# Seven moves in the order of a two-block transformer kernel's instructions

**Trace summary.** One profiled execution on the slowest core, in us unless ns is written; L12 is line 12 of the kernel. 1 busy time (PEld: TensorE's weight loads), 2 busy tenths in 40 slices (PEclk: granted clock), 3 DMA queues, 4 the chain that ended last, 5 costly groups with the idle time before them and its releaser, 6 DMA issues.

```text
span 1437.0 us, 23114 instructions
## 1 busy us (share of the span) xinstructions
PE 1389.0 (97%) x9540; PEld 1274.6 (89%) x9540; DVE 933.9 (65%) x1297; ACT 676.2 (47%) x984; POOL 224.7 (16%) x192
## 2 busy tenths in 40 slices
PE   7998999999999999999998999899999999999998
PEld 6998999999889899999997799899998888898887
DVE  5577656666765866666666767556668865656665
ACT  5545543344557445344346545344446553444443
POOL 2002211111320112111131300411112410110000
PEclk9999999999999999999999999999999997999999
DMA  8722355555573134775555254455554521255552
GB/s 222 222 88 89 99 196 176 183 195 180 152 193 111 60 118 147 240 228 185 176 182 163 96 175 148 152 171 176 192 195 145 165 93 41 89 176 176 185 204 79
DMA packets 164772, 225.01 MB, mean 157 GB/s; under 512 B 19081, under 2 KB 137865, under 8 KB 164668
## 3 DMA queue, kind: packets, MB, share of 16 engines
q1 hardware_dynamic: 164668, 223.55, 47.5%
HBM read 222.44 MB, written 1.09 MB: 156 GB/s over the span
## 4 chain that ended last, share of the span: by engine, by line
PE 38%; DVE 5%; issue 3%; ACT 2%; POOL 2%; DVEq 0%; ACTq 0%; POOLq 0%
PE ps L2554 6%; PE ps L2547 4%; PE ps L2549 4%; PE ps L2548 4%; PE ps L2556 3%; PE ps L2539 3%; PE ps L2540 3%; PE ps L2541 3%; PE ps L3217 1%; DVE w_lo L1503 1%; ACT w_hi L835 1%; POOL Pb L700 1%; DVE xT L1540 1%; PE ps L3226 1%; POOL hrs L734 1%
## 5 line engine op out<-in xcount | busy, mean ns | idle before, releaser
L1503 DVE TENSOR_TENSOR w_lo<-raw,w_hi 128x2048 fp32r<-128x2048 f32 (+4 forms) x206 | 470.4, 2298 | 222.3 <-ACT w_hi L835 219.7
L835 ACT ACTIVATE w_hi<-raw 128x2048 fp32r<-128x2048 f32 (+4 forms) x206 | 383.5, 1878 | 86.6 <-PE ps L2549 33.0
L2554 PE MATMUL ps<-xT,w_hi 128*128 128x512 f32 x976 | 346.1, 398 | 0.0
L2556 PE MATMUL ps<-xT,w_lo 128*128 128x256 f32 x976 | 274.0, 281 | 0.0
L2547 PE MATMUL ps<-xT,w_hi 128*128 128x256 f32 x768 | 225.7, 294 | 2.5 <-DVE xT L1923 1.8
L2554 PEld LDWEIGHTS ps<-xT,w_hi 128*128 128x128 f32 x976 | 183.4, 188 | 43.6
L2549 PE MATMUL ps<-xT,w_lo 128*128 128x256 f32 x768 | 217.9, 284 | 0.0
L2548 PE MATMUL ps<-xT,w_hi 128*128 128x256 f32 x768 | 217.9, 284 | 0.0
L2547 PE MATMUL ps<-hT,w_hi 128*128 128x256 f32 x640 | 182.4, 285 | 3.0 <-DVE w_lo L1503 2.2
L2556 PEld LDWEIGHTS ps<-xT,w_lo 128*128 128x128 f32 x976 | 184.4, 189 | 0.5
L2548 PE MATMUL ps<-hT,w_hi 128*128 128x256 f32 x640 | 181.8, 284 | 0.0
(11 more groups left out here) (344 smaller groups left out, 2280.1 us busy)
## 6 DMA issues: line engine op xcount, KB each, us to landing
raw<-in_w_up_dram SPq DMA_DIRECT2D x54, 1024.0 KB, 5.4
raw<-in_w_down_dram SPq DMA_DIRECT2D x54, 1024.0 KB, 6.0
raw<-in_w_gate_dram SPq DMA_DIRECT2D x22, 1024.0 KB, 5.4
raw<-in_w_in_dram SPq DMA_DIRECT2D x14, 1024.0 KB, 5.5
raw<-in_a_w_in_dram SPq DMA_DIRECT2D x10, 1024.0 KB, 5.2
raw<-in_w_o_dram SPq DMA_DIRECT2D x8, 1024.0 KB, 5.1
raw<-in_w_ple_gate_dram SPq DMA_DIRECT2D x8, 1024.0 KB, 4.9
raw<-in_w_out_dram SPq DMA_DIRECT2D x8, 1024.0 KB, 4.9
```

The costliest lines, as they stand in the source:

```text
L835: nc.scalar.activation(w_hi[:, p % RH, 0:piece_width(p)], raw[:, p % RR, 0:piece_width(p)], ACT.Copy).then_inc(E["hi_ready"], 1)
L1503: nc.vector.tensor_tensor(w_lo[:, p % RH, 0:w], raw[:, p % RR, 0:w], w_hi[:, p % RH, 0:w].bitcast(F32), ALU.subtract).then_inc(E["lo_ready ...
L2554: nc.tensor.matmul(bank[:, :].rearrange("p (w s) -> p w s", w=2), w[0][:, kk, c], x(slice(0, 2), k), start=start, stop=False, skip_group_c ...
L2556: return nc.tensor.matmul(bank[:, 0:S], w[1][:, kk, c], x(0, k), start=False, stop=stop, skip_group_check=True)
```

**Starting point.**

- median of 3 runs: 1442.91 us (1435.72 to 1446.65)
- the profiled execution's own time: 1438.75 us
- its span: 1437.0 us
- busy: TensorE / its weight loads: 97% / 89%
- busy: DVE / ACT / GpSimd: 65% / 47% / 16%
- share of the chain that ended last, TensorE: 38%
- granted TensorE clock, mean: 0.989
- block 2's memory products begin: about 768 us
- first mixing / its MLP: from about 800 us / about 895 us
- last layer's attention: about 1130 to 1245 us
- last DVE eviction (0.75 us) begins: 1432.48 us

**Task.**

```python
def second_block(x, mem, ...):
    mem_h = rmsnorm(mem, mem_norm)
    for layer in range(DEPTH):
        h = rmsnorm(x, mix_norm[layer])
        mkv = (mem_h @ mem_w_kv[layer]).reshape(b, m, 2, MEM_HEADS, HEAD_DIM)
        ...
        if layer < N_A:
            z = h @ a_w_in[layer]
            y_tok = short_conv_mixer(z[..., :3 * CONV_CH], a_conv_w[layer])
        else:
            z = h @ b_w_in[j]
            y_tok = nsa_mixer(...)   # three branches: compressed, selected, window
        y_mem = memory_attention(q_mem, mem_k, mem_v, mem_q_gain[layer])
        x = x + jnp.concatenate([y_tok, y_mem], axis=-1) @ w_out[layer]
        hm = rmsnorm(x, mlp_norm[layer])
        x = x + jnp.square(jax.nn.relu(hm @ w_up[layer])) @ w_down[layer]
        ...
```

**Patch.** Seven things are put in other places, and no arithmetic is changed. (1) ACT does a small copy as soon as GpSimd's first instruction is done, so its function table is loaded there. (2) The third memory piece (the first of layer 1's memory product) is split by ACT behind the second sigmoid of block 1's end and by DVE behind the fourth gate, and no longer behind all of them. (3) TensorE's wait for the nine turned rows stands behind the first mixing product, no longer ahead of it; blocks 2 and 3 of its input are made by ACT and DVE inside the eviction of the memory product. (4) In the first MLP of block 2 the statistics follow the second up block's two halves (before: the first half), and the spreading stands inside the third up block (before: right behind the second); ACT and DVE split one more piece, the first down piece, ahead of the loop. (5) The compressed branch's scores are done for one token half, and for the other a few steps later. (6) Turned outputs 0 and 2 stand behind the next head's scores and the output rows, no longer ahead of them, and the compressed values of step 20 behind the output rows. (7) The last down piece is handed over in three parts (before: two), and so is the store.

```diff
@@ -456,7 +456,7 @@
             s_done l_done e_done pt_done pte_done o_done o_evac
-            tok0_done ix_s ix_r ix_a m_ready tm_ready sb_z sb_a sb_l sb_s sb_nl sb_e
+            rows_done ix_s ix_r ix_a m_ready tm_ready sb_z sb_a sb_l sb_s sb_nl sb_e
             mem_in gn_in w2_in fn fn_ev hn_sq hn_r kn_ready v_ready qn_ready conv_y kd_ready flat_ready fhi flo
@@ -676,10 +676,11 @@
             load(FIRST[("w_out", 1)], len(PIECES))
-            for t in range(NT):
-                sp.wait_ge(E["out_ready"], t + 1)
-                sp.dma_start(out[t * P:t * P + P, :], xs[:, t, :]).then_inc(E["out_done"], 16)
-            sp.wait_ge(E["out_done"], 32)
+            for i, (t, c) in enumerate(((0, slice(0, D)), (1, slice(0, 512)), (1, slice(512, D)))):
+                sp.wait_ge(E["out_ready"], i + 1)
+                sp.dma_start(out[t * P:t * P + P, c], xs[:, t, c]).then_inc(E["out_done"], 16)
+            sp.wait_ge(E["out_done"], 48)
 
@@ -1136,7 +1137,7 @@
                     if c == 0 and not gated:
-                        split_upto(ups[0] + RH)
+                        split_upto(ups[0] + RH + (name == ("mlp", 0)))
                     if c == 0 and gated:
@@ -1177,6 +1178,9 @@
 
+            act.wait_ge(E["g_chain"], 1)
+            nc.scalar.activation(early[:, :], expo[:, 0:1], ACT.Copy)
             act.wait_ge(E["col_in"], 16)
@@ -1231,6 +1235,8 @@
                     nc.scalar.activation(two, two, ACT.Sigmoid).then_inc(E["sg_out"], 1)
+                    if q == 1 and l == DEPTH - 1:
+                        split_upto(p + 4 + RH)
                     if q:
@@ -1459,10 +1465,23 @@
             turned(5)
-            wide_evac(("mem_kv", 1), 2 * MEM_W, mkv[1], mrs)
+            def two_more():
+                for d in (2, 3):
+                    act.wait_ge(E["h_v"], KD * NORM["mix", 0] + d + 1)
+                    rounded(("mix", 0), ("mix", 0), d)
+            wide_evac(("mem_kv", 1), 2 * MEM_W, mkv[1], mrs, two_more)
             for j in range(6, 9):
                 turned(j)
-            prepared(("mix", 0), range(2, KD))
+            for d in range(4, KD):
+                act.wait_ge(E["h_v"], KD * NORM["mix", 0] + d + 1)
+                rounded(("mix", 0), ("mix", 0), d)
+                if d % 2:
+                    squared(("mix", 0), d - 3)
+                    squared(("mix", 0), d - 2)
+            squared(("mix", 0), KD - 2)
+            squared(("mix", 0), KD - 1)
             for l in range(DEPTH):
@@ -2061,6 +2080,8 @@
                 gates(3)
+                if not use:
+                    split_upto(last_piece(stage) + 1 + RH)
                 rests(1)
@@ -2456,8 +2477,13 @@
                 rest(GAIN["mix", 0], ("mix", 0), d)
-            wide_evac(("mem_kv", 1), 2 * MEM_W, mkv[1], mrs)
-            for d in range(2, KD):
+            def two_more():
+                for d in (2, 3):
+                    rest(GAIN["mix", 0], ("mix", 0), d)
+            wide_evac(("mem_kv", 1), 2 * MEM_W, mkv[1], mrs, after_=two_more)
+            for d in range(4, KD):
                 rest(GAIN["mix", 0], ("mix", 0), d)
@@ -2498,15 +2524,15 @@
             for t in range(NT):
-                if t == 0:
-                    dve.wait_ge(E["tok0_done"], 1)
-                else:
-                    dve.wait_ge(E["piece_used"], len(PIECES))
+                dve.wait_ge(E["rows_done"], t + 1)
                 for c in range(2):
+                    if t and c:
+                        dve.wait_ge(E["piece_used"], len(PIECES))
                     x = xs[:, t, 512 * c:512 * c + 512]
                                                        op1=ALU.add)
-                i.then_inc(E["out_ready"], 1)
+                    if t or c:
+                        i.then_inc(E["out_ready"], 1)
 
@@ -2648,7 +2674,8 @@
                                           False, kk == 1)
-                    i.then_inc(E["tok0_done" if t == 0 else "piece_used"], 1)
+                        if t or c:
+                            i.then_inc(E["piece_used" if t and c else "rows_done"], 1)
 
@@ -2739,7 +2766,9 @@
                                     i = by_weights(PS[bank_of(name, c) + which], j, x, k, ws, k, j * P, k == 0, k == KD - 1)
-                                if c == 1 and j == 0 and not gated:
+                                    if name == ("mlp", 0) and c == 2 and j == 0 and k == 4:
+                                        along(name)
+                                if c == 1 and j == (name == ("mlp", 0)) and not gated:
                                     stats(name)
@@ -2747,8 +2776,6 @@
                                 along(name)
-                        if c == 1 and not gated and name in SPREAD:
-                            along(name)
                     n["F"] += 1
@@ -3257,6 +3284,15 @@
 
+                def compressed_scores(t):
+                    for a in range(0, NSA_H, 2):
+                        c = (t * NSA_H + a) * 16
+                        m = nc.tensor.matmul(PS[1][:, c:c + 32], q8[:, a // 2, t * P:t * P + P],
+                                             kcT[:, a // HPG, :, :], start=True, stop=True)
+                    if t:
+                        m.then_inc(E["cs_done"], 1)
                 def compressed(i):
@@ -3289,12 +3325,7 @@
                         pe.wait_ge(E["kct_ready"], 1)
-                        for t in range(NT):
-                            for a in range(0, NSA_H, 2):
-                                c = (t * NSA_H + a) * 16
-                                m = nc.tensor.matmul(PS[1][:, c:c + 32], q8[:, a // 2, t * P:t * P + P],
-                                                     kcT[:, a // HPG, :, :], start=True, stop=True)
-                        m.then_inc(E["cs_done"], 1)
+                        compressed_scores(0)
                     if i in (16, 17):
@@ -3343,16 +3374,24 @@
                 for i in range(MEM_H, NL):
-                    if i in (6, 19, 23):
-                        pe.wait_ge(E["o_evac"], G0 + {6: GROUP_OUT[0], 19: COMP_OUT[0], 23: COMP_OUT[2]}[i])
-                        turned_pair({6: 6, 19: 0, 23: 2}[i])
+                    if i == 6:
+                        pe.wait_ge(E["o_evac"], G0 + GROUP_OUT[0])
+                        turned_pair(6)
                     if i + 1 < NL:
                         scores(i + 1)
-                    compressed(i)
+                    if i != 20:
+                        compressed(i)
                     if i >= ROWS_2:
                         out_rows(*BESIDE_2[i - ROWS_2])
+                    if i in (19, 23):
+                        pe.wait_ge(E["o_evac"], G0 + COMP_OUT[0 if i == 19 else 2])
+                        turned_pair(0 if i == 19 else 2)
+                    if i == 20:
+                        compressed(i)
                     transposes(i)
                     values(i - 1)
+                    if i == 14:
+                        compressed_scores(1)
                 values(NL - 1)
@@ -3368,6 +3407,7 @@
                 wide_product(("mq", 0), MEM_W, ("mix", 0))
+                pe.wait_ge(E["fn_ev"], 9)
                 p, x = FIRST["conv", 0], ring(("mix", 0))
@@ -3537,7 +3577,6 @@
                 turn(j)
-            pe.wait_ge(E["fn_ev"], 9)
             for l in range(DEPTH):
```

**Forecast.** TensorE, busy 97% of the span, was taken to set the time; the moves' gains sum to 18 us, less 3 us of new waits, so 15 us off 1442.9: 1428 us, range 1417 to 1439.

**After the run.** New time over old: 0.9887, so faster.

The changed kernel took 1422.05 us (median of 6 runs, 1420.93 to 1425.19) against 1439.59 us before (6 runs, 1433.58 to 1446.65). The ratio is 0.9887, with a 95% interval of 0.9857 to 0.9917. The profiled execution took 1421.39 us, its span is 1419.3 us (1437.0 before): 17.7 us to account for.

A forecast was written before the change was run, and what follows sets the result against it.

The forecast's parts named there:

- the start: Start of the kernel: ACT's 1.28 us table load, put ahead of first residual and rounding, costs nothing; about 1 us gained.
- the memory piece: Last piece of the memory product, split earlier: 3.5 of 4.5 us gained from a 2.8 us wait and lost clock.
- the first mixing product: First mixing product, started without the turned rows: may give 1 us, since DVE is full there.
- the attention: Last layer's attention: clock 0.72 over 36 us loses 10.1 us; splitting scores and hiding turned outputs regains half, 6 us.
- The first MLP of block 2: First MLP of block 2: waits of 2.6 and 2.2 us plus 1.7 us of clock make 6.5; 5.5 us counted.
- new waits: Whole kernel: 3 us of the 18 us summed gains expected back as new waits.
- The tail: End of the kernel: one of two last evictions comes off, 1 us gained.
- The strongest way to the other side: Last attention: slow clock stays, delayed turned outputs make the compressed product wait, some 7 us lost; 1446 us.

**Why the prediction was right in its total and wrong in four of its terms.**

The forecast was 1428 us, with 1417 to 1439 as its range, and 15 us off; measured were 1422.05 us, 17.5 us less than before, ratio 0.9887 (0.9857 to 0.9917). The main cause is TensorE's granted clock in the last layer's attention. It was 0.72 over 36 us before and is 1.00 now, and this stage gained 11.5 of the 17.7 us between the two profiled spans. With the two moves of this stage undone, and all others kept, the kernel took 1435.07 us. It is no matter of one profile: the mean clock was 0.9965 over the six runs of the changed kernel and 0.988 over 30 runs of the kernel before, which is some 12 us of TensorE time over the whole execution.

That the total came out so near is in part luck: the terms for the start, the memory piece and the first mixing product, 5.5 us together, gave 0.2 us, and the attention gave 5.5 us more than its 6.

- **The attention, said to give back half of its lost clock, 6 us: the mechanism was right, the size was too small.** All of it came back, 11.5 us with the waits. The compressed scores are 24 products of 32 columns, each with a full load of 128x128 weights. In one block they began at 1182.0 us, and the clock fell while they ran: it was 1.00 to 1183.5 us and 0.50 from 1184 to 1197 us, though TensorE's record, in which busy time is modelled, shows no idle time from 1170 to 1197 us. Split in two halves with output rows, transposes and values between them, and with nothing else changed, the kernel before took 1433.02 us (ratio 0.9953, 0.9924 to 0.9982) and the clock was 1.00 from 1176 to 1200 us. The second stretch follows a wait: with the turned outputs put back ahead of the scores, TensorE stood still for 1.3 us, and the clock behind it was 0.57 over 12 us, in the profiled run, the slowest of four. So it was in the kernel before: a wait of 1.6 us, then 0.53 over 7 us. That the wait causes it is the likely reading; in the other three runs the mean clock stayed at 0.998. By the Trainium skill (TensorE: Matmul & The Clock Gate, Part 1: The HAM clock gate) the default state is throttled, and activity releases the throttle. Here the clock fell with TensorE's record busy for all of the 14 us ahead, so busy time as the profile shows it did not tell whether the clock would hold. How much each of the two moves gives by itself in the changed kernel is not settled: undone singly they gave 1425.6 us (the scores) and 1425.6 us (the outputs), four runs each with ratios of 0.9892 and 0.9886, which can't be told from the changed kernel's. The table under this list has the stage's time in each profiled run.
- **The first MLP of block 2, 5.5 us: right.** The stage that holds it gained 4.7 us. The waits of 2.6 us (statistics on GpSimd's sum) and 2.2 us (first down piece on its low half) are gone, 1.5 us of new waits are there (0.8 us for the hidden low part and 0.7 us for a piece's low half), and the clock went from 0.93 to 1.00 over 24 us. With these moves alone put back the kernel took 1430.71 us (ratio 0.9921), the two waits were 2.6 and 2.2 us again, and in the profiled run the stage took 6.2 us more than in the changed kernel.
- **The memory piece, 3.5 us: wrong.** The wait of 2.8 us for the piece went and one of 2.4 us came, for the sums of the last norm of block 1. The split now stands ahead of the work that feeds those sums. On DVE the piece's 2.28 us pushed the last addition back by 2.45 us (774.66 to 777.11 us), and then GpSimd's last sum ran from 780.41 to 783.29 us, 2.88 us, where it took 0.73 us before. The clock of the stretch was 0.86 over 12 us before and after. From the first turned row to the first mixing's memory scores the stage took 60.0 us before and 59.7 us after. With only this piece put back late it took 58.5 us, in a single run that had the full clock there; the half clock of the other two is 1.7 us. The forecast took 3 us off its total for new waits and none off this term; 2.4 us of new waits came here, 1.5 us in the first MLP and 1.5 us in the next point.
- **The first mixing product without its wait for the turned rows, 1 us: wrong.** It starts earlier (the last turned row at 798.9 in place of 799.2 us, no 1.8 us wait for the last of their evictions), and then waits for DVE's low parts of its input, 2.6 us in four waits, where those were 1.1 us in three. DVE ends these low parts at nearly the same time: 808.48 us before, 808.25 us after. The forecast said itself that DVE is full there; that is what leaves nothing to gain.
- **The start, 1 us: wrong.** ACT's first rounding starts 1.31 us earlier (9.70 to 8.39 us), but DVE, which makes the low part of the same blocks, had its own copies to end first and starts on them at 10.53 us before and 10.50 us after. What moves is its first weight piece, by 0.25 us, and that is lost again before 160 us, where the two traces run level.
- **The tail, 1 us: right.** It gave 1.3 us. One eviction of 0.75 us, not two, follows the last product, and from its end to the end of the span it is 2.5 us in place of 3.1 us, with a last store half as large.

The strongest way to the other side, a slow clock that stays in the attention and a compressed product that waits for the later outputs, did not come: the wait for these outputs fell from 2.0 to 0.5 us, and the clock held. Its price did not add up either: with the attention's 6 us not gained and 7 us lost, the forecast's own terms give 1441 us, not the 1446 us that it names.

The last attention, from its first scores to the last norm's statistics, in the profiled runs (each of the three in which a move of this stage is undone is the slowest run of its kernel):

| kernel | us |
|---|---|
| before | 135.9 |
| before, with the compressed scores split | 128.3 |
| changed | 124.4 |
| changed, compressed scores in one block again | 136.8 |
| changed, turned outputs ahead again | 131.3 |
| changed, both of these | 141.0 |
| changed, the MLP of block 2 as before | 124.4 |
| changed, the memory piece late again | 124.4 |

The DVE rows at the start, kernel before and kernel after, that the fifth point rests on:

```profile
10.53 0.87 DVE L1540 SCALAR_TENSOR_TENSOR xT<-h,col,xT 128x256 fp32r<-128x256 f32 x2
11.54 1.18 DVE L1503 TENSOR_TENSOR w_lo<-raw,w_hi 128x976 fp32r<-128x976 f32 x1
```

```profile
10.50 0.87 DVE L1559 SCALAR_TENSOR_TENSOR xT<-h,col,xT 128x256 fp32r<-128x256 f32 x2
11.29 1.17 DVE L1522 TENSOR_TENSOR w_lo<-raw,w_hi 128x976 fp32r<-128x976 f32 x1
```

**What to carry to other kernels.**

Where TensorE shows no waiting and the stage is still slow, read the granted clock before looking for work to remove: here 36 us at 0.72 were worth more than all the waits of the stage, and spreading a block of tiny products between larger ones, together with hiding a short wait behind queued work, brought them back. A wait is worth its length only if the next thing in the queue is ready: before a piece is put earlier, ask what that delays on the engine that makes it, and which wait TensorE meets next. And where the clock comes and goes from run to run, one profile overstates or understates a move; several runs, with their clocks, are needed.

**What the runs showed of the hardware that was not expected.**

- The clock fell without idle time. In the kernel before TensorE was busy, by the profile, for 14.00 of the 14 us ahead of 1184 us, and the clock then was 0.50 for 13 us. The fall came while the 24 products of 32 columns ran. Windows, then these products (count, durations, first and last start):

```profile
1170.00:1184.00 14.00, 14.00 (x105) 12.86 (x103) 10.24 (x33) 8.69 (x28) 5.39 (x15) 0.98 0.07 14
1184.00:1197.00 13.00, 13.00 (x54) 11.95 (x54) 5.06 (x16) 2.88 (x12) 0.00 (x0) 0.50 0.20 67
```

```profile
L3295 PE MATMUL ps<-work x24: 276/286/401, 1182.0 to 1185.6; 128*128 128x32 f32 x24
```

- The same program draws a different clock from run to run. With the attention's two moves undone, twelve runs had a mean granted clock of 0.983 to 0.994 and took 1440.8 to 1428.1 us. With both moves in, six runs lie within 4.3 us. It shows in places that no edit touches, too: from 466 to 474 us the clock was 1.00 in the changed kernel's profiled run and 0.79 in that with only the memory piece put back late. The variation was larger than most moves of this change. The Trainium skill (TensorE: Matmul & The Clock Gate, Part 1: The HAM clock gate) says of the warm-up that it varies between runs of one kernel. Here the clock varied in the middle of the execution as well.
- A small GpSimd sum took four times as long beside a DVE operation with two SBUF inputs. GpSimd and DVE, kernel after:

```profile
780.41 2.88 POOL L702 TENSOR_TENSOR Pb<-Pb 128x256 f32<-128x256 f32 x1
...
780.41 2.29 DVE L1522 TENSOR_TENSOR w_lo<-raw,w_hi 128x2048 fp32r<-128x2048 f32 x1 [2.60 <-ACT w_hi L836]
```

Both start at 780.41 us, and the sum ends 0.59 us after DVE's operation. In the kernel before the same two met as well, but the sum began 0.01 us ahead, and it was DVE that paid:

```profile
777.93 0.73 POOL L701 TENSOR_TENSOR Pb<-Pb 128x256 f32<-128x256 f32 x1
...
777.94 5.06 DVE L1503 TENSOR_TENSOR w_lo<-raw,w_hi 128x2048 fp32r<-128x2048 f32 x2 [2.59 <-ACT w_hi L835]
```

The sum took 0.73 us, and the first of DVE's two operations 2.86 us, where it takes 2.29 us after; with the piece put back late it was 0.73 and 2.86 us again. The Trainium skill (SBUF — State Buffer, SBUF: two separate sides) says that the port pair which the two engines share is an exclusive lock: of a DVE operation with two SBUF inputs and a GpSimd operation that reads SBUF, the one that starts first gets it for its whole length, and the other is blocked. These rows agree.
